# A hybrid attention and convolution layer on eight cores: x3 and x3t transfers in three rooms each, far queries in pairs, and six output blocks in pieces

## The chip, the cores and the metric

The kernel runs as one program on the eight cores of one Trainium2 chip, cores 0 to 3 on one die and 4 to 7 on the other. Every core computes another 256 of the 2048 output rows. The metric is the time of the slowest core in device microseconds (us). A core has TensorE (PE, matmuls), VectorE (DVE), ScalarE (ACT), GpSimd (POOL) and SyncE (SP), which issues most of the DMA transfers. Each engine works through its own list of instructions in order, and waits at semaphores for the others.

## What is computed

One decoder layer, in fp32, on x of 2048 tokens by 1024:

```python
h = x * (1 + scale(c)) + shift(c)
[q, k, v | z_attn | u_x, g_b, g_c | z_conv | g_A, g_B] = h W_in + b_in
# A: three groups of 4 heads of 64, windows (128, dilation 1), (512, 4), (2048, 16), ALiBi,
#    the groups combined by a softmax over their log-sum-exps
y_A = (o * silu(z_attn)) W_pA
y_B = (g_b * conv3(g_c * u_x) * silu(z_conv)) W_pB      # causal depthwise conv of width 3
m   = sigmoid(g_A) * y_A + sigmoid(g_B) * y_B
x   = LayerNorm(alpha * x + gate(c) * (m W_out + b_out))
```

## The kernel before

**Products.** Each operand is split into a high part (a cast) and a low part (what the cast lost), and a product is three matmuls: high with high, low with high, high with low. So each weight tile of 128 x 1024 comes by DMA into `w_raw` (in pairs, 5 pairs of room), ACT casts its high part into one of five homes in `w_hi` (`round_w`, L977), and DVE subtracts to make `w_lo` (`split_w`, L1188). A tile's number in this chain is its split; `SPLIT_AFTER` says behind which item ACT and DVE do it, by when its home comes free (the last use of the tile that had it before) and when its raw pair has come.

**Order.** `plan()` lists the items that PE works through (`SEQ_PE`), and ACT and DVE walk the same list: eight steps of preparing h; the ends of q, k, v; then the fills (q, k, v1, then ux, gc, gb eight times, zc, za, ga, gm), with the attention items placed between them by tables; then `pc0` to `pc7` (the conv projection, L618, L620 and L623, with `cv_hi` and `lr` as the high and low parts of its input), `pa0` to `pa3` (the attention projection), and the output projection `out0` to `out7` (L954). ACT and DVE drain a PSUM bank behind each item. What ACT and DVE do for a split stands behind the item's own work.

**Far attention.** The third group (dilation 16) is done in eight tiles a. The item `S` of a tile (L727) makes its scores from two transfers of x, numbers r = 2a and 2a+1, called x3t in what follows (L565; four rooms). The item `V` (L779) weighs with the same rows in the other layout, x3 (L567; two rooms). SP sorts its transfers by the item that must be done before a room is free. The queries for these tiles, `qt0` to `qt7` (L874), are placed by `QT_AT` behind the fills q0, q1, k0, k1. They use two sets of PSUM banks in turn (score and outp), so qt n waits until ACT (L1084) and DVE (L1359) have drained qt n-2.

**Output.** Contraction block k of the output projection is `out k`. The first blocks are done whole, with all five pieces of the output (512, 512, 512, 256 and 256 columns; two banks of score, two of outp, one of turn). The last `TAIL` blocks are done piece by piece: all of them for the first piece, then for the second, and so on, and DVE takes a piece (`take`) and goes on with the LayerNorm while PE does the next. Each block has three products: high of m with high of W, low of m with high of W (it waits for `m_lo_done`), high of m with low of W (it waits for the split). `merged_lo(i)` on DVE makes m's low part for blocks 2i and 2i+1; the last one, `merged_lo(3)`, stands behind `out0` in the item list, and so behind all splits of the item `pa3` before it.

**The rows of y.** Ahead of the output projection DVE makes alpha * x + gate * b_out in two instructions (L1191, one for each 128 rows) at the item `pc1`.

Of the kernel before, what the change touches and what calls it, by code (L numbers as in the profile page):

```python
# [25 lines left out]
D = 1024  # L26
# [27 lines left out]
GW3 = D  # L54
X3T_ROOM = 4
I3 = OWN // DIL3
# [45 lines left out]

TAIL = 4
PIECES = ((0, 0, 512), (0, 512, 512), (1, 0, 512), (1, 512, 256), (1, 768, 256))
# [5 lines left out]
S_AT = {a: 4 + 2 * a for a in G3_TILES} | dict(zip(PAIRS, PAIRS_AT))  # L110
QT_AT = {0: (0,), 1: (1,), 2: (2, 3, 4), 3: (5, 6, 7)}

# [108 lines left out]
def split_no(t):  # L221
    return SPLITS.index(TILES.index(t))
# [13 lines left out]
SPLIT_AFTER = [-1] * KT  # L236
NOT_SOONER = {KT + 2: POS["q", 2, KA - 1], KT + 4: POS["v2", 2, 0]}
for _s in range(KT, len(SPLITS)):
    SPLIT_AFTER.append(max(LAST_USE[SPLITS[_s - HI]], freed_at(SPLITS[_s] // 2), SPLIT_AFTER[-1], NOT_SOONER.get(_s, -1)))

# [18 lines left out]
UNITS = [u for it in ENDS for u in units_of(it)]  # L259
UNITS_REST = [u for u in UNITS if u.w >= 512]  # L260


# [4 lines left out]
def build(nc, w_all, w_ada_t, xt_ext, x3_t, x3, x_own, cols_h, consts_h, b_out, ln_g, ln_b, out):  # L267
# [4 lines left out]
    with ExitStack() as top:  # L272
# [22 lines left out]
        with ExitStack() as same_place:  # L295
# [17 lines left out]
        gate_w3 = sb("gate_w3", [P, GW3])  # L313
        x3_in = flow[:, 2 * D:4 * D].rearrange("p (r d) -> p r d", r=2)
        x3t_in = [a.rearrange("p (k j) -> p k j", k=KT) for a in
                  (flow[:, 0:D], flow[:, D:2 * D], xr[:].rearrange("p s n -> p (s n)")[:, KT * OWN:KT * OWN + D], gate_w3[:])]
        gate_w = [xr[:].rearrange("p s n -> p (s n)")[:, KT * OWN:KT * OWN + D], gate_w3[:], flow[:, 2 * D:3 * D], flow[:, 3 * D:4 * D]]
# [78 lines left out]
        cols_in, consts_in = sem("cols_in"), sem("consts_in")  # L396
        x3t_sem = [sem(f"x3t_in{r}") for r in range(X3T_ROOM)]
        x3_sem = [sem(f"x3_in{r}") for r in range(2)]
        acc_free = [sem(f"acc_free{b}") for b in range(NACC)]
# [98 lines left out]
        with nc.Block() as block:  # L498
            @block.sync
            def _(sp):  # L500
# [4 lines left out]
                for r in range(DIL3):  # L505
                    jobs.append((POS["S", r // 2 - 2, 0] if r >= X3T_ROOM else POS["v2", 2, 0] if r == 2 else -1, 1, "x3t", r))
                    jobs.append((POS["V", r // 2 - 1, 0] if r >= 2 else POS["q", 0, 0], 2, "x3", r))
                for i in range(KT):
# [39 lines left out]
                for frees, _, what, n in sorted(jobs):  # L548
# [13 lines left out]
                    if what == "x3t":  # L562
                        if n == 2:
                            sp.wait_ge(nat_lo, KT)
                        sp.dma_start(x3t_in[n % X3T_ROOM], x3_t[n]).then_inc(x3t_sem[n % X3T_ROOM], 16)  # L565
                    if what == "x3":
                        sp.dma_start(x3_in[:, n % 2], x3[n]).then_inc(x3_sem[n % 2], 16)  # L567
                    if what == "rows":
# [45 lines left out]
            def _(pe):  # L614
# [101 lines left out]
                def scores_of_far(a):  # L716
                    if a >= 2:
                        pe.wait_ge(biased, a - 1)
                    to = score[:, a % 2]
                    if a == 0:  # L720
                        pe.wait_ge(qt_act, KT)
                        pe.wait_ge(qt_dve, KT)
                    for r in range(2):
                        pe.wait_ge(x3t_sem[(2 * a + r) % X3T_ROOM], 16 * ((2 * a + r) // X3T_ROOM + 1))
                    for k in range(KT):
                        for r in range(2):
                            mm = nc.tensor.matmul(to[r * HEAD:(r + 1) * HEAD, 0:J3], qx[:, k, 2 * a + r], x3t_in[(2 * a + r) % X3T_ROOM][:, k],  # L727
                                                  start=(k == 0), stop=(k == KT - 1), skip_group_check=True)
                    return mm
# [39 lines left out]
                def weigh_far(a):  # L769
# [5 lines left out]
                    for r in range(2):  # L775
                        pe.wait_ge(x3_sem[r], 16 * (a + 1))
                    for half in range(2):
                        for r in range(2):
                            mm = nc.tensor.matmul(outp[r * R3:(r + 1) * R3, half], pt[:, r * R3:(r + 1) * R3],  # L779
                                                  x3_in[:, r, half * 512:(half + 1) * 512], start=True, stop=True,  # L780
                                                  skip_group_check=True)
# [179 lines left out]
            def _(act):  # L961
# [10 lines left out]
                def round_w(s):  # L972
                    t = TILES[SPLITS[s]]
                    wait_raw(act, t)
                    if s >= HI - 1:
                        act.wait_ge(item_done, LAST_USE[SPLITS[max(s - HI, 0)]] + 1)
                    nc.scalar.copy(hi_tile(t), raw_tile(t, w_raw)).then_inc(hi_done, 1)  # L977
# [199 lines left out]
            def _(dve):  # L1177
# [161 lines left out]
                for n, it in enumerate(SEQ_PE):  # L1339
# [103 lines left out]
                    if it.kind == "pc" and it.a == 1:  # L1443
# [3 lines left out]
                        own(tt_op(bo_bc, bo_bc, gate_bc, ALU.mult))  # L1447
                        own_wait()
                        for tt in range(2):
                            own(stt(y[:, tt], y[:, tt], ALPHA, bo_bc, ALU.mult, ALU.add))  # L1450
# [164 lines left out]
```

## Time and profile before

| | us |
|---|---|
| three timed runs | 377.52, 388.93, 390.18 (median 388.93) |
| the profiled execution, its own time | 373.14 |
| its span on the slowest core (7) | 371.3 |
| spans of the eight cores | 369.0, 367.8, 367.3, 370.6, 368.0, 370.1, 367.6, 371.3 |
| PE busy on core 7 | 349.4 (94%) |
| DVE busy | 255.0 (69%) |
| ACT busy | 206.2 (56%) |
| DMA, mean | 228 GB/s |

A span goes from the first to the last instruction of a core. The profile lists for each engine the time it was busy, and for a gap in front of an instruction what released it. A row of the timeline has the start, the duration (of several instructions in a row, their count behind an x), the engine, the line of the kernel, the operation, its output and inputs and their shapes; in brackets stands the idle time ahead of it and what ended it. The granted clock is the share of TensorE's full speed that the chip gave in that stretch.

### The profile page before, as it was taken

The page shows a single profiled execution, that of the slowest core. Times are in us where ns is not written, and L with a number is a line of the kernel's source. Part 1 is how long each engine was busy: PE and PEld are TensorE (multiplying, and loading weights), DVE is VectorE, ACT ScalarE, POOL GpSimd, SP SyncE. Part 2 cuts the span into 40 slices and gives each one's busy share as a digit, 9 for nine tenths or more (in the row PEclk, how much of TensorE's full clock was granted, in tenths as well). Part 3 has the DMA queues.
Part 4 walks back from the last instruction along what each step waited for, and adds up shares of the span by engine and source line. Part 5 has one row for each costly group of instructions (what it writes and reads, how often), then busy time and mean ns, then how long its engine had stood idle before and what let it go on. Part 6 is the DMA issues. An engine that isn't in the chain of part 4 may idle for free.

```text
span 371.3 us, 7336 instructions; the slowest of 8 cores (367.3 to 371.3 us)
## 1 busy us (share of the span) xinstructions
PE 349.4 (94%) x2865; PEld 314.2 (85%) x2865; DVE 255.0 (69%) x468; ACT 206.2 (56%) x355; POOL 9.6 (3%) x13
## 2 busy tenths in 40 slices
PE   7778999989999899999999999999999999899991
PEld 6678889978997679877778698899999999799881
DVE  3886776756954056574877638588998655878867
ACT  2364759668545263454577457968557535532711
POOL 0001220000000000000000000000000000000000
PEclk9999999999999999999999999999999999999997
DMA  7999999987999999845668386446486776953003
GB/s 192 345 335 329 323 308 341 327 281 184 263 260 283 275 297 283 288 159 208 210 195 272 121 257 217 150 150 191 174 277 237 192 233 204 334 200 115 0 1 113
DMA packets 24137, 84.69 MB, mean 228 GB/s; under 512 B 2292, under 2 KB 3236, under 8 KB 23976
## 3 DMA queue, kind: packets, MB, share of 16 engines
q1 hardware_dynamic: 23960, 84.17, 70.9%
q8 instruction: 23, 0.38, 0.4%
q14 instruction: 10, 0.08, 0.1%
q10 hardware_dynamic: 144, 0.07, 0.1%
HBM read 83.15 MB, written 1.08 MB: 227 GB/s over the span
## 4 chain that ended last, share of the span: by engine, by line
PE 58%; DMA 21%; DVE 10%; ACT 4%; issue 3%; SPq 3%; DVEq 0%; ACTq 0%
DMA w_raw<-in_w_all 16%; PE acc L618 13%; PE acc L623 12%; PE acc L620 12%; PE score L727 4%; PE outp L779 3%; PE score L954 3%; DMA flow<-in_x 3%; DMA gate_d<-c_row 2%; PE acc L905 2%; ACT w_hi L977 2%; DVE w_lo L1188 2%; DVE wide L1191 2%; PE outp L804 1%; PE outp L954 1%
## 5 line engine op out<-in xcount | busy, mean ns | idle before, releaser
L1188 DVE TENSOR_TENSOR w_lo<-w_raw,w_hi 128x1024 fp32r<-128x1024 f32 x84 | 101.8, 1223 | 53.6 <-ACT w_hi L977 52.8
L977 ACT CAST w_hi<-w_raw 128x1024 fp32r<-128x1024 f32 x83 | 85.8, 1047 | 56.1 <-DMA w_raw<-in_w_all 29.3
L618 PE MATMUL acc<-h_hi,w_hi 128*128 128x256 f32 (+2 forms) x432 | 64.7, 292 | 0.2 <-ACTq L1114 0.2
L618 PEld LDWEIGHTS acc<-h_hi,w_hi 128*128 128x128 f32 x432 | 55.7, 190 | 8.1 <-issue 6.5
L623 PE MATMUL acc<-h_hi,w_lo 128*128 128x256 f32 (+2 forms) x432 | 61.3, 284 | 0.0
L620 PE MATMUL acc<-h_lo,w_hi 128*128 128x256 f32 (+2 forms) x432 | 61.3, 284 | 0.0
L623 PEld LDWEIGHTS acc<-h_hi,w_lo 128*128 128x128 f32 x432 | 56.3, 191 | 0.0
L620 PEld LDWEIGHTS acc<-h_lo,w_hi 128*128 128x128 f32 x432 | 56.3, 191 | 0.0
L983 ACT ACTIVATE prob<-prob,neg_m 128x128 f32<-128x128 f32 (+2 forms) x24 | 10.9, 454 | 30.8 <-DVE neg_m L1281 30.7
L779 PE MATMUL outp<-flow,prob_t 128*64 128x512 f32 x64 | 15.5, 604 | 1.3 <-DMA flow<-in_x 1.3
L670 PE MATMUL acc<-cv_hi,w_hi 128*128 128x256 f32 x48 | 8.9, 294 | 6.0 <-ACT cv_hi L1025 5.8
L670 PEld LDWEIGHTS acc<-cv_hi,w_hi 128*128 128x128 f32 x48 | 7.2, 188 | 8.3 <-ACT cv_hi L1025 5.4
L1146 ACT ACTIVATE wide<-acc,cols 128x256 f32<-128x256 f32 x16 | 7.6, 473 | 11.2 <-PE acc L623 11.2
L1385 DVE TENSOR_SCALAR wide<-acc,mod 128x128 f32<-128x128 f32 x32 | 10.9, 404 | 2.9 <-PE acc L892 2.9
L1111 ACT ACTIVATE wide<-acc,mod 128x128 f32<-128x128 f32 x32 | 12.0, 454 | 0.1
L1188 DVE TENSOR_TENSOR lr<-xr,cv_hi 128x768 fp32r<-128x768 f32 (+1 forms) x16 | 11.0, 687 | 0.7 <-ACT cv_hi L1025 0.6
L618 PE MATMUL acc<-cv_hi,w_hi 128*128 128x256 f32 x64 | 9.1, 284 | 1.7 <-DVE wide L1188 1.7
L1285 DVE RECIPROCAL rden<-den 128x1 f32<-128x1 f32 x24 | 3.9, 163 | 9.7 <-ACT prob L983 9.4
L611 POOL CAST h_lo<-lr 128x384 fp32r<-128x384 f32 x8 | 9.1, 1139 | 49.4 <-DVE lr L1188 49.4
L989 ACT ACTIVATE prob<-prob,rden 128x128 f32<-128x128 f32 (+2 forms) x24 | 10.0, 448 | 0.2
L779 PEld LDWEIGHTS outp<-flow,prob_t 128*64 128x64 f32 x64 | 4.0, 136 | 7.2 <-issue 5.7
L618 PEld LDWEIGHTS acc<-cv_hi,w_hi 128*128 128x128 f32 x64 | 8.2, 191 | 1.9 <-DVE wide L1188 1.9
(214 smaller groups left out, 617.0 us busy)
## 6 DMA issues: line engine op xcount, KB each, us to landing
w_raw<-in_w_all SPq DMA_DIRECT2D x40, 1024.0 KB, 7.5
flow<-in_x SPq DMA_DIRECT2D x16, 512.0 KB, 5.8
wide<-in_w_ada_t SPq DMA_DIRECT2D x12, 512.0 KB, 13.4
flow<-in_w_ada_t SPq DMA_DIRECT2D x8, 512.0 KB, 11.8
flow<-in_x_t SPq DMA_DIRECT2D x8, 512.0 KB, 7.1
w_raw<-in_w_all SPq DMA_DIRECT2D x7, 512.0 KB, 15.4
xr<-in_xt_ext SPq DMA_DIRECT2D x8, 384.0 KB, 12.9
gate_w<-in_x_t SPq DMA_DIRECT2D x4, 512.0 KB, 8.2
```

Source lines behind the costliest of these rows:

```text
L618: nc.tensor.matmul(to, w[0](k), x[0](k), start=(first and k == 0), stop=False, skip_group_check=True)
L620: nc.tensor.matmul(to, w[0](k), x[1](k), start=False, stop=False, skip_group_check=True)
L623: mm = nc.tensor.matmul(to, w[1](k), x[0](k), start=False, stop=(last and k == n - 1), skip_group_check=True)
L670: return nc.tensor.matmul(to, toks if u.values else w, w if u.values else toks, start=(first_of_bank and k == 0 and step == 0), stop=(k == ...
L727: mm = nc.tensor.matmul(to[r * HEAD:(r + 1) * HEAD, 0:J3], qx[:, k, 2 * a + r], x3t_in[(2 * a + r) % X3T_ROOM][:, k], start=(k == 0), stop ...
L779: mm = nc.tensor.matmul(outp[r * R3:(r + 1) * R3, half], pt[:, r * R3:(r + 1) * R3], x3_in[:, r, half * 512:(half + 1) * 512], start=True, ...
L954: mm = nc.tensor.matmul(y_ps[piece][:, 0:cols_n], toks, (hi, hi, lo)[step][:, first:first + cols_n], start=(k == 0 and step == 0), stop=(k ...
L977: nc.scalar.copy(hi_tile(t), raw_tile(t, w_raw)).then_inc(hi_done, 1)
L983: nc.scalar.activation(p, p, ACT.Exp, bias=neg_m[:, a:a + 1], accum_out=den[:, a:a + 1]).then_inc(exp_done, 1)
L1111: nc.scalar.activation(px_rows(it.a, k), acc[:, BANK_OF[n], k * P:(k + 1) * P], ACT.Identity, scale=mod[:, k:k + 1], bias=mod[:, KT + k:KT ...
L1188: return nc.vector.tensor_tensor(o, a, b, op)
L1385: nc.vector.tensor_scalar(px_rows(it.a, k), src[:, j * P:(j + 1) * P], mod[:, k:k + 1], mod[:, KT + k:KT + k + 1], ALU.mult, ALU.add).then ...
```

## The change

1. **Rooms.** x3t has three rooms instead of four, and the one that it gives up (`gate_w3`) becomes a third room of x3. Transfer r of x3t is now issued when `S` of tile (r - 3) // 2 is done, in place of r // 2 - 2; transfer r of x3 when `V` of tile (r - 3) // 2 is done, in place of r // 2 - 1.
2. **Far queries.** `QT_AT` puts two of them behind each of q0, q1, k0 and k1.
3. **One split later.** Split 14 (ux0's weights) is not done before k0.
4. **y.** Its two instructions go from pc1 to pc3 and pc5, one each.
5. **The output projection.** `TAIL` is 6 instead of 4. The high parts of blocks 5, 6 and 7 get homes in `cv_hi` (two) and `lr` (one), which are free once pc7 is done.

```diff
-X3T_ROOM = 4
+X3_ROOM = 3
...
-TAIL = 4
+TAIL = 6
...
-QT_AT = {0: (0,), 1: (1,), 2: (2, 3, 4), 3: (5, 6, 7)}
+QT_AT = {0: (0, 1), 1: (2, 3), 2: (4, 5), 3: (6, 7)}
...
-NOT_SOONER = {KT + 2: POS["q", 2, KA - 1], KT + 4: POS["v2", 2, 0]}
+NOT_SOONER = {KT + 2: POS["q", 2, KA - 1], KT + 4: POS["v2", 2, 0], KT + 6: POS["k", 0, 0]}
 for _s in range(KT, len(SPLITS)):
-    SPLIT_AFTER.append(max(LAST_USE[SPLITS[_s - HI]], freed_at(SPLITS[_s] // 2), SPLIT_AFTER[-1], NOT_SOONER.get(_s, -1)))
+    _home_free = POS["pc", KT - 1, 0] if TILES[SPLITS[_s]] in (("out", 5), ("out", 6), ("out", 7)) else LAST_USE[SPLITS[_s - HI]]
+    SPLIT_AFTER.append(max(_home_free, freed_at(SPLITS[_s] // 2), SPLIT_AFTER[-1], NOT_SOONER.get(_s, -1)))
...
+LATE_HOMES = {SPLITS.index(TILES.index(("out", n))): n - 5 for n in (5, 6, 7)}
...
-        x3_in = flow[:, 2 * D:4 * D].rearrange("p (r d) -> p r d", r=2)
+        x3_in = [flow[:, 2 * D:3 * D], flow[:, 3 * D:4 * D], gate_w3[:]]
         x3t_in = [a.rearrange("p (k j) -> p k j", k=KT) for a in
-                  (flow[:, 0:D], flow[:, D:2 * D], xr[:].rearrange("p s n -> p (s n)")[:, KT * OWN:KT * OWN + D], gate_w3[:])]
+                  (flow[:, 0:D], flow[:, D:2 * D], xr[:].rearrange("p s n -> p (s n)")[:, KT * OWN:KT * OWN + D])]
...
+        homes = [a.rearrange("p s n -> p (s n)")[:, first:first + D] for a, first in ((cv_hi[:], 0), (cv_hi[:], D), (lr[:], 0))]
+
         def hi_tile(t):
+            if split_no(t) in LATE_HOMES:
+                return homes[LATE_HOMES[split_no(t)]]
             return w_hi[:, split_no(t) % HI]
...
-                    jobs.append((POS["S", r // 2 - 2, 0] if r >= X3T_ROOM else POS["v2", 2, 0] if r == 2 else -1, 1, "x3t", r))
-                    jobs.append((POS["V", r // 2 - 1, 0] if r >= 2 else POS["q", 0, 0], 2, "x3", r))
+                    jobs.append((POS["S", (r - X3_ROOM) // 2, 0] if r >= X3_ROOM else POS["v2", 2, 0] if r == 2 else -1, 1, "x3t", r))
+                    jobs.append((POS["V", (r - X3_ROOM) // 2, 0] if r >= X3_ROOM else POS["q", 0, 0], 2, "x3", r))
...
-                    if s >= HI - 1:
+                    if s in LATE_HOMES:
+                        wait_item(act, "pc", KT - 1, 0)
+                    elif s >= HI - 1:
                         act.wait_ge(item_done, LAST_USE[SPLITS[max(s - HI, 0)]] + 1)
...
-                        own_wait()
-                        for tt in range(2):
+                    for tt in range(2):
+                        if it.kind == "pc" and it.a == 3 + 2 * tt:
+                            own_wait()
                             own(stt(y[:, tt], y[:, tt], ALPHA, bo_bc, ALU.mult, ALU.add))
```

The lines move by 8 (SP, PE) or 10 (ACT, DVE), so that L618 before is L626 after; the rows below have each kernel's own.

**PE, around the second fill.** Before, behind q0 and qt0, PE has q1 (L618, L620 and L623 with 256 columns), qt1 (into outp) and then k0 (384 columns):

```order
L618 MATMUL acc<-h_hi,w_hi 128x256 x8
L620 MATMUL acc<-h_lo,w_hi 128x256 x8
L623 MATMUL acc<-h_hi,w_lo 128x256 x8
L874 MATMUL outp<-o_hi,w_hi 128x256 x2
L874 MATMUL outp<-o_hi,w_lo 128x256 x2
L874 MATMUL outp<-o_lo,w_hi 128x256 x2
L874 MATMUL outp<-o_hi,w_hi 128x256 x2
L874 MATMUL outp<-o_hi,w_lo 128x256 x2
L874 MATMUL outp<-o_lo,w_hi 128x256 x2
L618 MATMUL acc<-h_hi,w_hi 128x384 x8
L620 MATMUL acc<-h_lo,w_hi 128x384 x8
L623 MATMUL acc<-h_hi,w_lo 128x384 x8
```

After, qt1 stands ahead of these rows, and q1 (L626, L628 and L631) is followed by qt2 (into score) and qt3 (into outp):

```order
L626 MATMUL acc<-h_hi,w_hi 128x256 x8
L628 MATMUL acc<-h_lo,w_hi 128x256 x8
L631 MATMUL acc<-h_hi,w_lo 128x256 x8
L882 MATMUL score<-o_hi,w_hi 128x256 x2
L882 MATMUL score<-o_hi,w_lo 128x256 x2
L882 MATMUL score<-o_lo,w_hi 128x256 x2
L882 MATMUL score<-o_hi,w_hi 128x256 x2
L882 MATMUL score<-o_hi,w_lo 128x256 x2
L882 MATMUL score<-o_lo,w_hi 128x256 x2
L882 MATMUL outp<-o_hi,w_hi 128x256 x2
L882 MATMUL outp<-o_hi,w_lo 128x256 x2
L882 MATMUL outp<-o_lo,w_hi 128x256 x2
```

So qt2 now comes right behind q1, and k0, which stood between qt1 and qt2, behind qt3.

**SP's queue, around the first far tiles.** L520 are weight pairs, L565 x3t, L567 x3. Before, x3t 4 and 5 (into `flow`) are issued behind S0, 6 and 7 (into `xr` and `gate_w`) behind S1, 8 and 9 behind S2, x3 2 and 3 behind V0:

```order
L520 DMA w_raw<-in_w_all 128x2x1024 x3
L565 DMA flow<-in_x_t 128x1024 x2
L520 DMA w_raw<-in_w_all 128x2x1024
L565 DMA xr<-in_x_t 128x1024
L565 DMA gate_w<-in_x_t 128x1024
L520 DMA w_raw<-in_w_all 128x2x1024
L565 DMA flow<-in_x_t 128x1024 x2
L520 DMA w_raw<-in_w_all 128x2x1024
L567 DMA flow<-in_x 128x1024 x2
```

After, x3t 3 and 4 are issued behind S0, 5 and 6 (into `xr` and `flow`) behind S1, 7 and 8 behind S2, x3 3 and 4 behind V0:

```order
L528 DMA w_raw<-in_w_all 128x2x1024 x3
L573 DMA flow<-in_x_t 128x1024 x2
L528 DMA w_raw<-in_w_all 128x2x1024
L573 DMA xr<-in_x_t 128x1024
L573 DMA flow<-in_x_t 128x1024
L528 DMA w_raw<-in_w_all 128x2x1024
L573 DMA flow<-in_x_t 128x1024
L573 DMA xr<-in_x_t 128x1024
L528 DMA w_raw<-in_w_all 128x2x1024
L575 DMA flow<-in_x 128x1024 x2
```

So each S is followed by the transfer for the second half of the next S and the first half of the one after it, where before it was followed by both halves of the next but one.

**DVE, the last splits.** Before, behind the third low part of m (h_lo) DVE has two splits, the fourth low part, and then three splits, the last row being the first take:

```order
L1188 TENSOR_TENSOR wide<-acc,wide 128x512
L1188 TENSOR_TENSOR wide<-wide 128x512
L1188 TENSOR_TENSOR h_lo<-wide,h_hi 128x2x256
L1188 TENSOR_TENSOR w_lo<-w_raw,w_hi 128x1024 x2
L1188 TENSOR_TENSOR h_lo<-wide,h_hi 128x2x256
L1188 TENSOR_TENSOR w_lo<-w_raw,w_hi 128x1024 x3
L1188 TENSOR_TENSOR wide<-score,wide 128x512
```

After, the splits of blocks 5 to 7 (from cv_hi and lr) stand ahead of the fourth low part:

```order
L1198 TENSOR_TENSOR wide<-acc,wide 128x512
L1198 TENSOR_TENSOR wide<-wide 128x512
L1198 TENSOR_TENSOR h_lo<-wide,h_hi 128x2x256
L1198 TENSOR_TENSOR w_lo<-w_raw,w_hi 128x1024 x2
L1198 TENSOR_TENSOR w_lo<-w_raw,cv_hi 128x1024 x2
L1198 TENSOR_TENSOR w_lo<-w_raw,lr 128x1024
L1198 TENSOR_TENSOR h_lo<-wide,h_hi 128x2x256
L1198 TENSOR_TENSOR wide<-score,wide 128x512
```

The three splits have moved from behind the low part of blocks 6 and 7 to ahead of it.

## Rows read from the trace of the kernel before

**Rows 1.** The page, busy time, share of the span and instructions of each engine.

```profile
PE 349.4 (94%) x2865; PEld 314.2 (85%) x2865; DVE 255.0 (69%) x468; ACT 206.2 (56%) x355; POOL 9.6 (3%) x13
```

**Rows 2.** The cores: span from first to last instruction, mean granted clock.

```profile
core 0: 369.0 us, clock 0.991
...
core 3: 370.6 us, clock 0.989
...
core 5: 370.1 us, clock 0.986
...
core 7: 371.3 us, clock 0.994
```

**Rows 3.** PE's waits, core 7: waiter, releaser, us in total, times, longest.

```profile
PE outp L874 <- issue: 1.3, 1, 1.3
PE outp L874 <- ACT wide L1084: 0.7, 1, 0.7
```

**Rows 4.** PE's waits, the first row of core 0, the others of core 3.

```profile
PE outp L874 <- issue: 0.5, 1, 0.5
...
PE acc L618 <- DVE wide L1188: 1.9, 1, 1.9
PE outp L874 <- issue: 0.8, 1, 0.8
```

**Rows 5.** Timeline, core 7, at the second fill: start, us, instruction, count.

```profile
71.52 1.66 PE L618 MATMUL acc<-h_hi,w_hi 128*128 128x384 f32 x8
...
71.88 1.15 DVE L1359 TENSOR_SCALAR wide<-score,mod 128x256 f32<-128x256 f32 x2
```

**Rows 6.** Landings: x3t issued at 92.8; x3t at 100.6; x3 at 113.5.

```profile
DMA to landing us min/median/max: 5.6/6.1/6.7
...
DMA to landing us min/median/max: 6.6/7.1/7.7
...
DMA to landing us min/median/max: 9.9/10.3/10.8
```

**Rows 7.** Timeline of PE, core 7: first row of S1, S2, V1.

```profile
98.56 0.32 PE L727 MATMUL score<-xr,wide 128*64 128x128 f32 x1
...
106.48 1.97 PE L727 MATMUL score<-flow,wide 128*64 128x128 f32 x32
...
124.82 1.94 PE L779 MATMUL outp<-flow,prob_t 128*64 128x512 f32 x8 [1.33 <-DMA flow<-in_x]
```

**Rows 8.** Timeline of DVE and PE, core 7, at pc4.

```profile
321.17 2.36 DVE L1191 SCALAR_TENSOR_TENSOR wide<-wide 128x1024 f32<-128x1024 f32 x2
...
323.92 1.22 PE L618 MATMUL acc<-cv_hi,w_hi 128*128 128x256 f32 x8 [1.69 <-DVE wide L1188]
```

**Rows 9.** Timeline of PE, core 7: start of out2, start of the pieces.

```profile
346.85 0.63 PE L954 MATMUL score<-w_hi,h_hi 128*128 128x512 f32 x2
...
352.41 0.40 PE L954 MATMUL score<-w_hi,h_hi 128*128 128x512 f32 x1
```

**Rows 10.** Timeline of DVE, core 7, at the last splits.

```profile
346.79 2.36 DVE L1188 TENSOR_TENSOR w_lo<-w_raw,w_hi 128x1024 fp32r<-128x1024 f32 x2 [1.03 <-ACT w_hi L977]
349.06 0.69 DVE L1188 TENSOR_TENSOR h_lo<-wide,h_hi 128x512 fp32r<-128x512 f32 x1
349.67 3.49 DVE L1188 TENSOR_TENSOR w_lo<-w_raw,w_hi 128x1024 fp32r<-128x1024 f32 x3
```

**Rows 11.** Timeline of PE and DVE, core 7: last matmul, last take.

```profile
363.35 0.28 PE L954 MATMUL turn<-w_lo,h_hi 128*128 128x256 f32 x1
...
364.18 0.42 DVE L1188 TENSOR_TENSOR wide<-turn,wide 128x256 f32<-128x256 f32 x1
```

**Rows 12.** Core 5: PE's timeline; windows (us, engines' busy time, granted clock, DMA, GB/s).

```profile
78.82 0.39 PE L874 MATMUL outp<-o_hi,w_hi 64*128 64x256 f32 x2 [2.24 <-issue]
...
80.00:82.00 2.00, 2.00 (x15) 1.78 (x13) 1.73 (x4) 1.77 (x4) 0.00 (x0) 0.50 0.86 297
82.00:84.00 2.00, 2.00 (x10) 2.00 (x9) 0.39 (x1) 0.42 (x1) 0.00 (x0) 0.67 0.37 150
```

More of the change, by code:

```diff
@@ L396, in build @@
         cols_in, consts_in = sem("cols_in"), sem("consts_in")
-        x3t_sem = [sem(f"x3t_in{r}") for r in range(X3T_ROOM)]
-        x3_sem = [sem(f"x3_in{r}") for r in range(2)]
+        x3t_sem = [sem(f"x3t_in{r}") for r in range(X3_ROOM)]
+        x3_sem = [sem(f"x3_in{r}") for r in range(X3_ROOM)]
         acc_free = [sem(f"acc_free{b}") for b in range(NACC)]
@@ L564, in _ @@
                             sp.wait_ge(nat_lo, KT)
-                        sp.dma_start(x3t_in[n % X3T_ROOM], x3_t[n]).then_inc(x3t_sem[n % X3T_ROOM], 16)
+                        sp.dma_start(x3t_in[n % X3_ROOM], x3_t[n]).then_inc(x3t_sem[n % X3_ROOM], 16)
                     if what == "x3":
-                        sp.dma_start(x3_in[:, n % 2], x3[n]).then_inc(x3_sem[n % 2], 16)
+                        sp.dma_start(x3_in[n % X3_ROOM], x3[n]).then_inc(x3_sem[n % X3_ROOM], 16)
                     if what == "rows":
@@ L723, in scores_of_far @@
                     for r in range(2):
-                        pe.wait_ge(x3t_sem[(2 * a + r) % X3T_ROOM], 16 * ((2 * a + r) // X3T_ROOM + 1))
+                        pe.wait_ge(x3t_sem[(2 * a + r) % X3_ROOM], 16 * ((2 * a + r) // X3_ROOM + 1))
                     for k in range(KT):
                         for r in range(2):
-                            mm = nc.tensor.matmul(to[r * HEAD:(r + 1) * HEAD, 0:J3], qx[:, k, 2 * a + r], x3t_in[(2 * a + r) % X3T_ROOM][:, k],
+                            mm = nc.tensor.matmul(to[r * HEAD:(r + 1) * HEAD, 0:J3], qx[:, k, 2 * a + r], x3t_in[(2 * a + r) % X3_ROOM][:, k],
                                                   start=(k == 0), stop=(k == KT - 1), skip_group_check=True)
@@ L775, in weigh_far @@
                     for r in range(2):
-                        pe.wait_ge(x3_sem[r], 16 * (a + 1))
+                        pe.wait_ge(x3_sem[(2 * a + r) % X3_ROOM], 16 * ((2 * a + r) // X3_ROOM + 1))
                     for half in range(2):
@@ L779, in weigh_far @@
                             mm = nc.tensor.matmul(outp[r * R3:(r + 1) * R3, half], pt[:, r * R3:(r + 1) * R3],
-                                                  x3_in[:, r, half * 512:(half + 1) * 512], start=True, stop=True,
+                                                  x3_in[(2 * a + r) % X3_ROOM][:, half * 512:(half + 1) * 512], start=True, stop=True,
                                                   skip_group_check=True)
```

## The prediction

> **What bounds the kernel now.** I read the page first, then the cores, PE's waits on four cores, and the timeline at the places that the diff touches. The page gives PE 349.4 of 371.3 us [rows 1], so the span is PE's matmuls plus the few moments in which PE waits, and an edit counts only by what it does to those waits or to what follows the last matmul. The slowest core is 7, but core 3 is 0.7 us behind it, core 5 is 1.2 and core 0 is 2.3 [rows 2]: whatever only core 7 gains soon stops counting. The diff touches three sorts of wait on core 7: the far queries' L874 for 1.3 and 0.7 us [rows 3], one V tile for 1.33 [rows 7], one pc tile for 1.69 [rows 8]. Core 0 has neither of the last two and only 0.5 of the first, core 3 has the pc wait and 0.8 of the first [rows 4]; the 0.7 is the same on every core. So at best 4 to 5 us can go on core 7, and the first thing to ask is which new waits stand on all cores.
>
> **y's two instructions (to pc3 and pc5).** In DVE's order they stand ahead of the product that frees pc's bank and take 2.36 us; PE's pc4 then waits 1.69 [rows 8]. Moved apart by two items, each (half, 1.2 us) lies in DVE's idle time. The bank comes free near 321.6 instead of 323.9, and PE would be there at 322.2: **−1.7** on core 7, −1.9 on core 3, nothing on core 0. If DVE had no idle time there, one of them would cost at most its 1.2.
>
> **x3 in three rooms.** V1 needs transfers 2 and 3. Today both are issued at 113.5, after V0; the first lands 9.9 us later, at 123.4, the second at 124.7, and PE waits from 123.5 to 124.82 [rows 6, 7]. Transfer 2 now goes at q0 and 3 is the first after V0, so it lands about when PE comes: **−1.3** on core 7 alone. If it landed like the second (10.8 us) nothing would be gained.
>
> **x3t in three rooms instead of four.** This pays for it. A transfer that S(a+1) reads is now issued only when S(a) is done. From S0's end (92.7) to S1 are 5.8 us, from S1's end (100.5) to S2 5.9 [rows 7]; behind S2 a V tile stands in every gap, which makes them longer. The x3t transfers issued at just these two moments landed after 5.6 us and after 6.6 at the quickest [rows 6]. By these S1 waits 0, at most 0.8, and S2 0.7. I take 0.5 and 0.7, **+1.2** on core 7. Bounds: 0 with 5.6 at both places; 8.0 if both take the 9.9 us of the x3 transfer [rows 6], (92.7 + 9.9 − 98.6) + (100.5 + 9.9 − 106.5). I take the low side because the rows come from the same queue, size and moment. SP's weight pairs pass by one transfer sooner at the start, and PE waits for no weights there, so that counts nothing. What stands behind a late S on PE is the next item, and its softmax on ACT and DVE, which has slack.
>
> **The far queries in pairs.** The score bank of qt0 is drained by ACT, then by DVE, whose 1.15 us start at 71.88, behind a w_lo, and end at 73.03. In PE's row qt2 used to follow k0; now it follows q01 and comes to this bank at 71.52 [rows 5]: a new wait of 1.5, with qt3 and k0 queued behind it and ACT's and DVE's drains waiting for those. It takes the place of 1.3 + 0.7 = 2.0 on core 7 (**−0.5**), of 0.5 + 0.7 on core 0 (**+0.3**), of 0.8 + 0.7 on core 3 (0) [rows 3, 4] and of 2.24 + 0.7 on core 5 (−1.4) [rows 12]. The later pairs are 4 us of k apart and wait for nothing. Between 0 (bank drained by ACT alone) and 2.2 (core 5's) I take 1.5. Moving ux0's split behind k0 hides under the same k0 and k1 matmuls.
>
> **Six blocks in pieces.** This term decides. Blocks 0 and 1 stay whole and end at 346.85 as now. Before, blocks 2 and 3 take 5.56 us more, and the pieces begin at 352.41 [rows 9]: a block is 2.78, its quarter of 512 columns 0.695. In the new order the first piece begins at 346.85 and reaches block k after (k − 2) × 0.695 us. Its second product needs m's low part, its third the weight's. DVE makes these. Before: two w_lo from 346.79 to 349.15, m's last low part at 349.06 for 0.69, then three w_lo in 3.49 [rows 10]. Now all five w_lo stand ahead of that low part, since the casts no longer wait for blocks 0 to 2 to leave their homes. DVE is in order, so:
> - w_lo 2 is done at 349.15, PE wants it at 348.70 (block 4, third product): 0.45.
> - w_lo 3 is done at 350.28, PE, by then 0.45 late, wants it at 349.85: 0.43.
> - five w_lo end at 346.79 + 2.36 + 3.49 − 0.1 = 352.5 and m's low part for blocks 6 and 7 at 353.2; PE, now 0.88 late, wants it at 350.74: 2.45.
>
> Sum **+3.3**. Every core has the same spacing, so all pay. Queued behind the wait on PE are all the other pieces, and for them wait DVE's takes and the LayerNorm, so it goes straight to the end. ACT is not in it: it casts in less time than DVE's 1.16 us for a w_lo. Bounds: 0 if the low part were made first, 4.0 if another 0.7 us of DVE's work came between. The homes in cv_hi and lr are free from pc7 on, some 10 us before those casts, and the seven weight transfers are the same; both count nothing. If cv_hi were late the casts would wait, and PE would wait with them, one for one.
>
> **The end.** The last matmul ends at 363.63 and its result is taken at 364.18, since DVE is still busy with the piece before [rows 11]. Each piece now holds six blocks instead of four and lasts half as long again, so DVE has caught up: **−0.5** (bounds 0 and 0.55).
>
> **What a wait of PE costs beyond itself.** On core 5 PE stood still for 2.24 us until 78.82, and then, fully busy, was granted 0.50 in 80 to 82 and 0.67 in 82 to 84, the first the lower of its two levels, 1.2 of 2.4 GHz [rows 12]. The work of 4 us took 1.0 + 0.67 us longer: 1.7. Over the eight cores 8 of 14 waits of PE of about this length were followed by such a fall. So the new 2.45 gets 1.7 behind it, with the chance that this gives.
> [...]
>
> **The sum.** Core 7: 371.3 − 1.7 − 1.3 − 0.5 + 1.2 + 3.3 − 0.5 = 371.8. Core 0: 369.0 + 0.3 + 3.3 − 0.5 = 372.1. Core 3: 370.6 − 1.9 + 2.8 = 371.5. Core 5: 370.1 − 1.4 + 2.8 = 371.5, and 1.7 less if its fall at 78.82 goes with the wait. So core 0 now ends last, at 372.1, and the gains of core 7 vanish behind it. With the clock's 1.7 that is 373.8, and with the 1.84 us that the profiled run has around its span (373.14 − 371.3) 375.6: 2.5 us, 0.7%, above the profiled 373.1.
> The three runs shown took 377.5, 388.9 and 390.2, 4 to 17 us above the profiled one. I put the 2.5 on the lowest of them: **380**.
>
> **Rivals**, at the level of the profiled run:
> - The pieces wait and the clock falls, as summed: 375.6. Chance 0.50.
> - The pieces wait, the clock stays: 373.9. For it: 6 of the 14 like waits cost no clock. 0.25.
> - The change does what it says, no wait in the pieces: it needs m's last low part before the fourth w_lo, and DVE's order speaks against it. Core 0: 369.0 + 0.3 − 0.5 = 368.8, or 370.6. 0.10.
> - Slower by over 2%: x3t's transfers land late. At 9.9 us S1 and S2 wait 8.0 instead of 1.2, so core 7 comes to 378.6, with the clock 380.3, and the run to 382.1, +2.4%. It decides from a landing of 9.2 on, where the two waits sum to 6.5. Against it stand 5.6 and 6.6; for it the 9.9 and 10.8 of the same queue 13 us later. 0.10.
> - Faster by over 2% would need 7.5 us; all waits that the edits can take away are 1.7 + 1.3 + 2.0 + 0.5 = 5.5. With what else I may have missed, 0.05.
>
> A measurement of this kernel tells about 2% from no change. Slower: the 0.10, and a little of the first case if the clock stays low longer, 0.12; faster 0.05; same 0.83. The likeliest case's own range is 373.5 to 377.5 in the profiled run. The runs shown are spread more than any case: the range goes from the third rival at the profiled level, 371, to the highest run plus 2.5, 393.
>
> **What would show it.** In the changed profile: PE's pieces of blocks 6 and 7 with an idle time of about 2.4 us released by DVE's h_lo, and a slice with a granted clock of 0.5 behind it; five w_lo in one row on DVE ahead of that h_lo; no wait at pc4 and V1; the second far query pair waiting about 1.5; S1 and S2 waiting under 1 each; the last take right behind the last matmul. I am wrong if DVE makes the low part earlier, if S1 or S2 wait 3 us and more, or if core 7 is still last by 2 us.

## The result, and the profile after

| | before | after |
|---|---|---|
| runs | 22 | 22 |
| median, us | 375.89 | 379.19 |
| lowest, us | 373.45 | 376.07 |
| ratio after to before | | 1.0083 (95% interval 1.0063 to 1.0104) |
| span of the profiled execution, slowest core, us | 371.3 (core 7) | 377.5 (core 5) |

The change makes the kernel 0.8% slower, some 3.1 us. The number on record, 380, lies 0.8 us from the median after, and the range holds it; but set beside the median shown then (388.93 of three runs) the same number says 2.3% faster, and that is the wrong way. The ratio leaves out disturbed runs, 6 of the 22 before and 7 of the 22 after, which the medians in the table include; two of the three runs shown then were such ones, and even the third, 377.52, stands above the median of 22.

The cores after, to be set beside [rows 2]:

```profile
core 0: 373.1 us, clock 0.983
...
core 3: 373.1 us, clock 0.985
...
core 5: 377.5 us, clock 0.979
...
core 7: 375.7 us, clock 0.983
```

Every core is slower, not one alone, and every core has a lower mean clock. PE's waits on core 7, the columns as in [rows 3]:

```profile
PE score L962 <- DVE h_lo L1198: 2.1, 1, 2.1
PE score L882 <- ACT wide L1094: 1.7, 1, 1.7
...
PE score L962 <- DVE w_lo L1198: 0.3, 2, 0.2
...
PE score L735 <- DMA flow<-in_x_t: 0.2, 1, 0.2
```

The waits of V1 and of pc4 [rows 7, 8] are gone from core 7. Two new ones stand there, and they stand with the same size (2.1 and 1.6 to 1.7) on all eight cores. The last row is x3t's; on core 5 it is 0.7 and on core 1 1.4, the most. One core, 4, still has a pc wait (1.3).

The output projection of core 7, PE:

```profile
350.60 0.40 PE L962 MATMUL score<-cv_hi,h_hi 128*128 128x512 f32 x1
353.13 0.80 PE L962 MATMUL score<-cv_hi,h_lo 128*128 128x512 f32 x1 [2.14 <-DVE h_lo L1198]
353.73 0.63 PE L962 MATMUL score<-w_lo,h_hi 128*128 128x512 f32 x1
...
356.53 0.40 PE L962 MATMUL score<-w_hi,h_hi 128*128 128x512 f32 x1
```

and DVE at the same place, which answers to [rows 10]:

```profile
346.71 2.36 DVE L1198 TENSOR_TENSOR w_lo<-w_raw,w_hi 128x1024 fp32r<-128x1024 f32 x2 [1.03 <-ACT w_hi L987]
348.99 2.35 DVE L1198 TENSOR_TENSOR w_lo<-w_raw,cv_hi 128x1024 fp32r<-128x1024 f32 x2
351.26 1.22 DVE L1198 TENSOR_TENSOR w_lo<-w_raw,lr 128x1024 fp32r<-128x1024 f32 x1
352.39 0.68 DVE L1198 TENSOR_TENSOR h_lo<-wide,h_hi 128x512 fp32r<-128x512 f32 x1
```

Five w_lo in a row, the low part of m behind them, done at 353.07, and PE goes on at 353.13. Block 6's first product (350.60) then took 0.40 us, the ones behind the wait 0.63: the windows of core 7, and of core 1 for the same stretch (us, busy time of PE, PEld, DVE, ACT and POOL, granted clock, DMA share, GB/s), show why:

```profile
354.00:356.00 2.00, 2.00 (x6) 1.52 (x6) 0.22 (x1) 0.00 (x0) 0.00 (x0) 0.50 0.00 0
...
354.00:356.00 2.00, 2.00 (x9) 1.66 (x10) 0.54 (x1) 0.00 (x0) 0.00 (x0) 1.00 0.00 0
```

Core 7 (first row) does six matmuls at the lower level of the clock while core 1 does nine. Core 1 has the same wait of 2.14 us; it is the only core of eight whose clock stayed.

The far queries on core 7, PE, ACT and DVE, beside [rows 5]:

```profile
75.21 0.39 PE L882 MATMUL score<-o_hi,w_hi 64*128 64x256 f32 x2 [1.66 <-ACT wide L1094]
...
76.54 0.47 PE L882 MATMUL outp<-o_lo,w_hi 64*128 64x256 f32 x2
...
71.54 1.05 ACT L987 CAST w_hi<-w_raw 128x1024 fp32r<-128x1024 f32 x1 [0.18 <-ACT q L1063]
72.50 1.18 ACT L1094 ACTIVATE wide<-score,mod 128x256 f32<-128x256 f32 x2
...
72.63 1.23 DVE L1198 TENSOR_TENSOR w_lo<-w_raw,w_hi 128x1024 fp32r<-128x1024 f32 x1 [0.38 <-ACT w_hi L987]
73.89 1.12 DVE L1369 TENSOR_SCALAR wide<-score,mod 128x256 f32<-128x256 f32 x2
```

The drains of qt0 stand behind the cast and the subtraction of a split, and end at 73.7 and 75.0. They are no later than before: DVE's drain starts 5.2 us behind the first far query in both kernels. What is new is that PE comes back to their bank sooner. Here too the matmuls grow behind the wait, from 0.28 us to 0.47, and the window of core 7 behind it shows the lower level of the clock:

```profile
77.00:79.00 2.00, 2.00 (x11) 1.78 (x9) 1.51 (x3) 1.59 (x3) 0.00 (x0) 0.50 1.04 356
```

The end, which answers to [rows 11]:

```profile
368.23 0.28 PE L962 MATMUL turn<-w_lo,h_hi 128*128 128x256 f32 x1
...
368.54 0.42 DVE L1198 TENSOR_TENSOR wide<-turn,wide 128x256 f32<-128x256 f32 x1 [1.02 <-PE turn L962]
```

Now DVE waits for the last product, where before the product waited for DVE.

Four points of PE's timeline cut each core's span into stretches that can be compared: the first matmul of the far queries, the first of ux0 (its shape is 128 x 258), the first of out0, and the end of the last matmul. The stretches are differences of these times, in us; the second row of a pair has the range over the cores.

| stretch | before, mean | after, mean |
|---|---|---|
| start to the far queries | 66.8 | 67.8 |
| | 66.3 to 68.1 | 66.4 to 70.0 |
| far queries to ux0 | 21.1 | 21.2 |
| | 20.2 to 23.4 | 20.4 to 22.1 |
| ux0 to out0 | 251.0 | 251.0 |
| | 250.2 to 253.6 | 250.2 to 252.5 |
| out0 to the last matmul | 22.34 | 27.3 |
| | all eight | 25.8 to 28.5 |
| last matmul to the end | 7.7 | 7.3 |
| | 7.7 | 7.2 to 7.7 |

The loss is in one stretch: out0 to the last matmul, 5.0 us in the mean and 3.5 to 6.2 on the single cores. The stretch up to the far queries differs by up to 3.6 us from core to core (66.4 to 70.0 after). Its mean is 66.2 to 66.8 in the experiments below, also in those that keep the changed kernel's start, so the 67.8 is not the change's doing. The profiled execution after happens to have a long one, on core 5 above all, and the one before, 373.14, lies below all 22 timed runs; so the two profiled executions differ by 6.2 us, where the timed runs differ by some 3.

### The profile page after: what moved, and what is told of

The parts are those of the page before. It is cut to its first block, busy times and chain, and to the rows that moved or that the text cites. A ratio compares the mean times of both kernels' runs of the same rounds, so it can differ in the third digit from the quotient of the medians.

```text
span 377.5 us, 7344 instructions; the slowest of 8 cores (371.9 to 377.5 us)
## 1 busy us (share of the span) xinstructions
PE 354.3 (94%) x2865; PEld 318.1 (84%) x2865; DVE 254.8 (67%) x468; ACT 206.5 (55%) x355; POOL 11.7 (3%) x13
## 4 chain that ended last, share of the span: by engine, by line
PE 70%; DMA 9%; DVE 9%; ACT 6%; issue 3%; SPq 2%; DVEq 0%; ACTq 0%
PE acc L626 15%; PE acc L631 14%; PE acc L628 14%; DMA w_raw<-in_w_all 8%; PE score L735 4%; PE outp L787 3%; DVE w_lo L1198 2%; PE acc L678 2%; ACT w_hi L987 2%; PE acc L913 2%; PE score L962 2%; DMA flow<-in_x_t 2%; PE outp L962 2%; DVE wide L1198 2%; PE outp L678 1%
## 5 line engine op out<-in xcount | busy, mean ns | idle before, releaser
L1198 DVE TENSOR_TENSOR w_lo<-w_raw,w_hi 128x1024 fp32r<-128x1024 f32 x81 | 98.3, 1223 | 58.7 <-ACT w_hi L987 57.9
L987 ACT CAST w_hi<-w_raw 128x1024 fp32r<-128x1024 f32 x80 | 83.0, 1048 | 53.3 <-DMA w_raw<-in_w_all 28.3
L626 PE MATMUL acc<-h_hi,w_hi 128*128 128x256 f32 (+2 forms) x432 | 66.0, 296 | 0.2 <-ACTq L1124 0.2
L626 PEld LDWEIGHTS acc<-h_hi,w_hi 128*128 128x128 f32 x432 | 56.8, 192 | 8.2 <-issue 6.7
L628 PE MATMUL acc<-h_lo,w_hi 128*128 128x256 f32 (+2 forms) x432 | 61.4, 285 | 0.0
L631 PE MATMUL acc<-h_hi,w_lo 128*128 128x256 f32 (+2 forms) x432 | 61.4, 284 | 0.0
L628 PEld LDWEIGHTS acc<-h_lo,w_hi 128*128 128x128 f32 x432 | 56.5, 191 | 0.0
L631 PEld LDWEIGHTS acc<-h_hi,w_lo 128*128 128x128 f32 x432 | 56.3, 191 | 0.0
L678 PE MATMUL acc<-cv_hi,w_hi 128*128 128x256 f32 x48 | 9.2, 302 | 7.7 <-ACT cv_hi L1035 4.9
L678 PEld LDWEIGHTS acc<-cv_hi,w_hi 128*128 128x128 f32 x48 | 7.8, 200 | 9.6 <-ACT cv_hi L1035 5.5
L735 PE MATMUL score<-flow,wide 128*64 128x128 f32 x176 | 15.7, 276 | 0.0
L735 PEld LDWEIGHTS score<-flow,wide 128*64 128x64 f32 x176 | 13.8, 137 | 0.8 <-issue 0.5
L619 POOL CAST h_lo<-lr 128x384 fp32r<-128x384 f32 x8 | 11.1, 1392 | 50.2 <-DVE lr L1198 50.2
L1180 ACT ACTIVATE wide<-wide,nmu 128x1024 f32<-128x1024 f32 x2 | 2.3, 1151 | 16.1 <-DVE nmu L1505 16.1
L735 PE MATMUL score<-xr,wide 128*64 128x128 f32 x80 | 9.8, 275 | 0.7 <-DMA flow<-in_x_t 0.7
```

The lines of the kernel that those rows point to most:

```text
L619: nc.gpsimd.tensor_copy(natural(h_lo[:, k]), late(lr[:, k % X_ROOM], P - PART // DIL2)).then_inc(nat_lo, 1)
L626: nc.tensor.matmul(to, w[0](k), x[0](k), start=(first and k == 0), stop=False, skip_group_check=True)
L628: nc.tensor.matmul(to, w[0](k), x[1](k), start=False, stop=False, skip_group_check=True)
L631: mm = nc.tensor.matmul(to, w[1](k), x[0](k), start=False, stop=(last and k == n - 1), skip_group_check=True)
L678: return nc.tensor.matmul(to, toks if u.values else w, w if u.values else toks, start=(first_of_bank and k == 0 and step == 0), stop=(k == ...
L1198: return nc.vector.tensor_tensor(o, a, b, op)
```

## The experiments

All ratios are to the kernel before on the same chip. Its median is 371.8 to 372.4 us in these comparisons and was 375.9 in that of the result, so ratios from different comparisons can be set against each other only roughly. "Low part" is m's last low part, "the changed kernel" the one of the diff.

**1. Low part ahead of the splits.** One edit to the changed kernel:

```diff
                         if it.a:
                             merged_lo(it.a - 1)
-                    if n == POS["out", 0, WHOLE_K]:
-                        merged_lo(KT // 2 - 1)
+                        if it.a == KT // 2 - 1:
+                            merged_lo(it.a)
```

> The changed kernel with one edit: DVE makes m's last low part at pa3, ahead of the five splits. Theory 1 (the changed kernel lost its time in the pieces): PE's 2.1 us wait for h_lo and the fall of the clock behind it (about 1.7 us) go, so the ratio to the kernel before falls from 1.008 by about 0.010, to 0.998 (0.995 to 1.001). Rival (the loss lies elsewhere, in the far queries' new wait or in the start of the program, and the pieces' wait is hidden by the tail): the ratio stays at 1.006 or more.

Measured: 1.0013 (0.9989 to 1.0038). The rival falls: the wait for h_lo and the fall of the clock are gone on all eight cores, and out0 to the last matmul takes 24.31 us on each of them. DVE of core 7 now makes the low part (the second of the two h_lo) ahead of the five w_lo:

```profile
342.18 1.46 DVE L1198 TENSOR_TENSOR h_lo<-wide,h_hi 128x512 fp32r<-128x512 f32 x2
343.90 2.36 DVE L1198 TENSOR_TENSOR w_lo<-w_raw,w_hi 128x1024 fp32r<-128x1024 f32 x2 [0.26 <-ACT w_hi L987]
```

The stretch is 3.0 less than the mean after, but still 2.0 more than before, and the ratio stays just above the range of 0.995 to 1.001 that was expected.

**2. Split 13 behind the far queries qt0 and qt1.** One edit to the changed kernel:

```diff
-NOT_SOONER = {KT + 2: POS["q", 2, KA - 1], KT + 4: POS["v2", 2, 0], KT + 6: POS["k", 0, 0]}
+NOT_SOONER = {KT + 2: POS["q", 2, KA - 1], KT + 4: POS["v2", 2, 0], KT + 5: POS["qt", 1, 1], KT + 6: POS["k", 0, 0]}
```

> The changed kernel with one edit: split 13 (k1's weights) is done behind the far queries qt0 and qt1 instead of behind q0, so that its cast and subtraction no longer stand ahead of the drains of qt0. Theory 1 (the wait of 1.7 us at qt2, and the clock's fall that followed it on four of eight cores, are the second part of the loss): the wait goes to 0.3 us or less, and the ratio to the kernel before falls from 1.008 to about 1.002 (1.000 to 1.005). Rival (the drains are late whatever stands ahead of them): the wait stays over 1 us and the ratio stays within 0.002 of 1.008.

Measured: 1.0042 (1.0021 to 1.0064). PE's wait at the far queries is at most 0.3 on every core, and the stretch from them to ux0 takes 18.9 to 19.3 us, where it was 20.4 without and 21.9 with the clock's fall. So the wait came from the split's work that stood ahead of the drains.

**3. Both edits,** those of experiments 1 and 2, in the changed kernel.

> The two edits together (low part ahead of the splits, split 13 behind qt1). If the two losses are independent they add: 1.008 less 0.010 less 0.006, about 0.992 (0.988 to 0.996), faster than the kernel before. If they share one cause, or another core's start then sets the end: 0.996 to 1.000.

Measured: 0.9961 (0.9942 to 0.9981). The two losses add, as far as intervals of some 0.002 tell: from 1.0083 (of the result's comparison) the first edit alone takes 0.0070 and the second 0.0041, together 0.0111, and both at once take 0.0122. That it is not 0.992 is again the 2.0 us that experiment 1 left, which PE's idle times show poorly, here on core 0:

```profile
343.33 0.50 PE L962 MATMUL score<-w_lo,h_hi 128*128 128x512 f32 x1 [0.17 <-DVE w_lo L1198]
343.66 0.40 PE L962 MATMUL score<-cv_hi,h_hi 128*128 128x512 f32 x1
343.90 0.40 PE L962 MATMUL score<-cv_hi,h_lo 128*128 128x512 f32 x1
344.46 0.50 PE L962 MATMUL score<-w_lo,h_hi 128*128 128x512 f32 x1 [0.17 <-DVE w_lo L1198]
344.80 0.39 PE L962 MATMUL score<-cv_hi,h_hi 128*128 128x512 f32 x1
```

A block of the first piece now takes 344.46 − 343.33 = 1.13 us, DVE's time for a w_lo, in place of 0.69. The idle column shows 0.17 for a block, since matmuls overlap; the starts lose 0.44. Four such blocks and a little are the 2.0 us, of which the waits list only 0.7.

**4. PE kept busy in the wait.** In the changed kernel eight matmuls into an unused bank stand ahead of the wait for h_lo; nothing reads them.

```diff
                             if step == 1:
+                                if k == KT - 2 and it.b == 0:
+                                    for _ in range(8):
+                                        nc.tensor.matmul(acc[:, 0], m_hi[:, k, 0:P], hi[:, 0:512], start=True, stop=True, skip_group_check=True)
                                 pe.wait_ge(m_lo_done, k // 2 + 1)
```

> The changed kernel with one edit: eight matmuls of 512 columns into an unused bank stand on PE ahead of the wait for h_lo in the first piece (their result is read by nothing). Theory 1 (the wait costs its 2.1 us and a fall of the clock of about 1.7 us besides): the low part comes as late as before and PE goes on at the same moment, but the granted clock stays at 1.0 behind it; the ratio falls from 1.008 to about 1.004. Rival (the clock falls for another reason than PE standing still, or its fall costs nothing at the end): the clock still falls in that stretch, or the ratio stays within 0.002 of 1.008.

Measured: 1.0051 (1.0024 to 1.0079). PE of core 7:

```profile
347.76 2.02 PE L958 MATMUL acc<-cv_hi,h_hi 128*128 128x512 f32 x8
350.07 0.50 PE L965 MATMUL score<-cv_hi,h_lo 128*128 128x512 f32 x1 [0.29 <-DVE h_lo L1201]
350.42 0.40 PE L965 MATMUL score<-w_lo,h_hi 128*128 128x512 f32 x1
350.65 0.39 PE L965 MATMUL score<-lr,h_hi 128*128 128x512 f32 x1
```

and the window behind it:

```profile
350.00:352.00 2.00, 1.93 (x8) 1.61 (x9) 0.37 (x2) 0.00 (x0) 0.00 (x0) 1.00 0.00 0
```

The low part is as late as ever and PE goes on when it comes, but the matmuls keep their 0.39 and the clock its 1.00. Out0 to the last matmul takes 25.80 to 25.85 on all eight cores, as on core 1 of the changed kernel (25.83), where the clock stayed by itself. The seven others of that run take 27.2 to 27.5, one 28.5. So the waits of the pieces cost 3.5 us over the 22.34 of before, and the clock 1.4 to 1.7 more, once 2.7.

**5. Four blocks in pieces.** One number of the changed kernel, the rest stays:

```diff
-TAIL = 6
+TAIL = 4
```

> The changed kernel with one number back: four blocks in pieces instead of six (the homes and the order of the splits stay). Theory 1 (six blocks bring PE to m's last low part 5.6 us sooner than DVE's order can make it): PE now comes to it behind the five splits, no wait in the pieces and no fall of the clock there, only the 0.5 us at the end lost again; ratio to the kernel before 0.999 (0.997 to 1.002). Rival (the five splits or the homes cost, not the number of pieces): 1.006 or more.

Measured: 0.9991 (0.9969 to 1.0013), with 22.34 us from out0 to the last matmul on all cores. The five splits and the homes cost nothing that can be told as long as PE comes to them 5.6 us later; the number of blocks in pieces is what brings them onto PE's path.

**6. The last part alone.** The kernel before with `TAIL = 6`, the three homes and their splits (the lines of the diff on `_home_free`, `LATE_HOMES`, `homes`, `hi_tile` and `round_w`):

```diff
-TAIL = 4
+TAIL = 6
...
+    _home_free = POS["pc", KT - 1, 0] if TILES[SPLITS[_s]] in (("out", 5), ("out", 6), ("out", 7)) else LAST_USE[SPLITS[_s - HI]]
...
+            if split_no(t) in LATE_HOMES:
+                return homes[LATE_HOMES[split_no(t)]]
```

> The kernel before with the last part of the change alone: six blocks in pieces and the three homes in the conv's place. Theory 1: the wait of 2.1 us for h_lo and 0.3 for w_lo on every core, the clock's fall on most, 0.5 won at the end; ratio 1.008 (1.006 to 1.011), as much as the whole change. Rival (the tail's wait costs only with the change's other parts): 1.003 or less.

Measured: 1.0143 (1.0099 to 1.0188), more than expected and a larger ratio than that of the whole change. Its pieces are those of the changed kernel: h_lo 2.1 on all cores, 25.8 us without and 27.4 with the fall of the clock, once 28.6. The two ratios would leave a gain of 0.6% to the rest of the change, but that is not shown. Their intervals overlap, they come from different comparisons, and the median of this run, 378.62 us, is no longer than the 379.19 of the whole change; it is the kernel before that took 371.80 here and 375.89 there. Experiment 5, the change without its six blocks in pieces, gives the rest 0.1%, not told from none. In this run the pc wait stands on three cores (0.7, 1.2 and 2.6 us), where the changed kernel has it on one.

**7. y alone.** The kernel before with y's two instructions at pc3 and pc5.

```diff
-                        own_wait()
-                        for tt in range(2):
+                    for tt in range(2):
+                        if it.kind == "pc" and it.a == 3 + 2 * tt:
+                            own_wait()
                             own(stt(y[:, tt], y[:, tt], ALPHA, bo_bc, ALU.mult, ALU.add))
```

> The kernel before with y's two instructions at pc3 and pc5, nothing else. By the prediction the pc wait of 1.7 to 1.9 us goes on the cores that have it (two of eight in the profile), so the slowest core gains between nothing and 1.7: ratio 0.998 (0.996 to 1.000). Rival (the instructions delay the drains of pc3 and pc5 instead): the wait comes back two or four tiles later and the ratio is 1.000 or more.

Measured: 0.9978 (0.9954 to 1.0002), as expected, with an interval that still touches 1. One core of eight keeps a pc wait (0.9).

**8. The rooms alone.** The kernel before with three rooms each for x3t and x3 (all lines of the diff with `X3_ROOM`, `x3_in` and `x3t_in`):

```diff
-X3T_ROOM = 4
+X3_ROOM = 3
...
+        x3_in = [flow[:, 2 * D:3 * D], flow[:, 3 * D:4 * D], gate_w3[:]]
```

> The kernel before with three rooms each for x3t and x3, nothing else. By the prediction 0 to 1.3 us are won at V1 and 0 to 1.5 lost at S1 and S2, on different cores: ratio 1.000 (0.998 to 1.003). Rival (x3t's transfers land late, in 9 us and more): S1 and S2 wait 3 us and more on some core, ratio over 1.008.

Measured: 0.9987 (0.9966 to 1.0007). No core waits for x3t, so the rival falls. But the far queries wait less as well: in place of the 0.5 to 2.2 us that PE waited ahead of qt3, seven cores have one wait of 0.6 to 0.7 at the next query (the eighth keeps 1.4), and the stretch to ux0 is down from a mean of 21.1 us to 20.3. ACT of core 7 before, and then in this run:

```profile
74.63 1.05 ACT L977 CAST w_hi<-w_raw 128x1024 fp32r<-128x1024 f32 x1 [2.71 <-DMA w_raw<-in_w_all]
...
71.40 1.05 ACT L977 CAST w_hi<-w_raw 128x1024 fp32r<-128x1024 f32 x1 [0.17 <-DMA w_raw<-in_w_all]
72.36 1.21 ACT L1084 ACTIVATE wide<-outp,mod 128x256 f32<-128x256 f32 x2
```

ACT stood for 2.71 us at a cast whose weights were not there, with the drain of a far query queued behind it. With one x3t transfer less ahead of them at the start, the cast starts 5.5 us after the first far query instead of 8.0.

**9 to 12. From the two mendings, one thing taken away at a time.** All four on one chip: both mendings with the rooms of before (four and two); with `TAIL = 4`; with the low part first but the far queries and split 14 in the order of before; and both mendings once more. Against the kernel with both mendings, the second and the third are

```diff
-TAIL = 6
+TAIL = 4
```

```diff
-NOT_SOONER = {KT + 2: POS["q", 2, KA - 1], KT + 4: POS["v2", 2, 0], KT + 5: POS["qt", 1, 1], KT + 6: POS["k", 0, 0]}
+NOT_SOONER = {KT + 2: POS["q", 2, KA - 1], KT + 4: POS["v2", 2, 0]}
-QT_AT = {0: (0, 1), 1: (2, 3), 2: (4, 5), 3: (6, 7)}
+QT_AT = {0: (0,), 1: (1,), 2: (2, 3, 4), 3: (5, 6, 7)}
```

and the first takes back the lines of experiment 8.

> The kernel with both mendings (low part ahead of the splits, split 13 behind qt1), and the rooms of x3t and x3 as before the change (four and two). Theory 1: with split 13 out of the way nothing at the far queries hangs on the third weight pair any more, so the rooms are worth only V1's 0 to 1.3 us less S1's and S2's 0 to 1.4: the same as with the new rooms, within 0.002 of 0.996. Rival (the rooms' main effect is the weight pair that lands sooner): 0.999 or more.

> The kernel with both mendings, and four blocks in pieces instead of six. By the prediction's term for the end six blocks are worth 0.5 us; the four waits for w_lo of 0.17 that six blocks still have take 0.7 back. So this one should be the same as with six, 0.995 to 0.997. Rival (the end gains more than 0.5, since DVE's backlog before the last take is larger): 0.998 or more.

> The kernel with the low part ahead of the splits, and the far queries and split 14 in the order from before the change. With the new rooms the weights come sooner, and the far queries then wait twice 0.7 us, as in the run of the rooms alone, in place of 1.7 once: 0.998 to 1.000, between the low part alone (1.001) and both mendings (0.996). Rival (with four waits of 0.7 or with the 1.3 of the kernel before): 1.001 or more.

> The kernel with both mendings once more, beside the three runs that each take one thing from it, on the same chip. Expected as on the first chip: 0.996 (0.994 to 0.998), no wait of PE over 0.7 us behind the first 60 us. If the first ratio was luck of the chip: 0.999 or more.

| both mendings, and | ratio | interval |
|---|---|---|
| nothing else | 0.9943 | 0.9920 to 0.9965 |
| the old rooms | 0.9957 | 0.9935 to 0.9979 |
| four blocks in pieces | 0.9909 | 0.9877 to 0.9941 |
| (low part only) the old far queries | 0.9975 | 0.9953 to 0.9997 |

The first ratio (0.9961 in experiment 3) was no luck, though x3t's wait came to 0.8 and 1.1 on two cores, over the 0.7 expected. The rooms make no difference that can be told once split 13 is out of the way: theory 1 of that run stands. The old order of the far queries costs about 0.3%; each core then waits twice 0.7 there, and the stretch to ux0 takes 20.15 us instead of 18.9. So the pairs win only once split 13 is out of their way: with it in the way, in experiment 1, the stretch took 20.4 us, and 21.9 on the core whose clock fell.

The run with four blocks went past what either theory gave it. PE's first rows of the pieces on core 0, with no wait in front of any:

```profile
347.47 0.40 PE L962 MATMUL score<-w_hi,h_hi 128*128 128x512 f32 x1
347.71 0.40 PE L962 MATMUL score<-w_hi,h_lo 128*128 128x512 f32 x1
347.94 0.39 PE L962 MATMUL score<-w_lo,h_hi 128*128 128x512 f32 x1
348.17 0.40 PE L962 MATMUL score<-cv_hi,h_hi 128*128 128x512 f32 x1
```

My expectation had taken the 0.7 us of the listed waits for the price of six blocks. It is the 2.0 of experiment 3: out0 to the last matmul is 22.34 us here and 24.31 with six, and the end takes some 0.5 more (7.7 to 7.2 us on most cores), so that four are about 1.5 us better, as measured (368.91 to 370.37). This version is the fastest: 0.9% faster than the kernel before and some 1.7% faster than the changed kernel, the latter an estimate from two ratios of different comparisons.

## Why the prediction was wrong

- **The number's level: the step that failed.** The sum gave 2.5 us more than the profiled execution, and the median went up by 3.3. But "I put the 2.5 on the lowest of them: 380" put a rise of 0.7% on a base that three runs with a spread of 13 us did not give, and 380 stands below their median of 388.93: a number that says faster, under a text that argued slower. With 22 runs the base is 375.9, 2.8 above the profiled 373.1, and the same sum gives 378.4. The ratio that the sum gave, 1.007 of whatever level the kernel before has, is inside the measured interval; the level was not to be had from the three runs. That 380 lies within 0.8 us of the median after is luck: its base, 377.52, was 1.6 too high and its rise 0.8 too low.
- **Six blocks in pieces: held.** Predicted 0.45 + 0.43 + 2.45 = 3.3 us; on the core whose clock stayed the stretch grew by 25.83 − 22.34 = 3.5. The order of DVE, its two kinds of row and PE's 0.695 us for a block were enough. As PE's view lists it, the wait is 2.14 + 0.34; the rest is in the starts.
- **The clock behind the wait: held, with its chance.** Predicted 1.7 at 2 in 3; measured 1.4 to 1.7 (once 2.7) on 7 of 8 cores after; over the three profiles that have this wait (after, experiments 2 and 6) it fell on 16 of 24 cores. Experiment 4 shows that it is the standing still: the same lateness with a busy PE loses no clock on any core. The Trainium skill ("TensorE: Matmul & The Clock Gate", section "Why this matters for your kernels") advises against idle gaps of TensorE between bursts of matmuls from a certain length on. The waits here, 2.14 us, are shorter than that, so by its rule the pieces would cost 3.5 us and no more; the measured 4.9 to 6.2 on seven cores, with the granted clock of 0.50 on core 7, decide against it.
- **The far queries: half.** Predicted a new wait of 1.5 in place of what was there; measured 1.6 to 1.7 on all cores. What I left out is the clock behind this wait: it fell on four of eight cores (0.50 on core 7, above) and the stretch took 21.9 us there instead of 20.4. The price of a wait of PE was written beside one of the two new waits and not beside the other.
- **The weights: missed.** "PE waits for no weights there, so that counts nothing": PE did not, but ACT did, 2.71 us on core 7, and PE's qt3 waited 1.3 us for the drain that stood behind ACT's cast (experiment 8). That is why the rooms alone shorten the far queries' stretch; the ratio of that run, 0.9987, is not told from 1.
- **y, x3, x3t, the end: near.** V1's wait and pc4's are gone on core 7, whose stretch from ux0 to out0 fell from 253.6 to 250.6 us, by the 1.7 + 1.3 of the sum. But pc's wait remains on one core of eight, x3t costs 0 to 1.4 against 1.2 taken for core 7 (0.2 there), and the mean of that stretch over the cores stayed at 251.0. The end gave 0.4 of the 0.5.
- **Which core ends last: missed.** It was taken from one execution. Core 0, expected last at 372.1 and 373.8 with the clock's fall, ended at 373.1. Core 5, put at 371.5 and 373.2 with the fall, ended at 377.5, and the profiled execution took 379.33 us, past the 373.5 to 377.5 that the prediction gave for it. The start alone varies by more (66.4 to 70.0 us after, 70.0 on core 5) than the differences that I weighed between cores 0, 3, 5 and 7.

## What to carry to other kernels

Where work is brought forward on the engine that bounds, ask in what order the feeding engines make what it needs; here one subtraction that stood behind three more instructions than before cost most of 5 us, and 3 of them came back when it alone was moved. Count a new standstill of TensorE with the clock behind it, at every place where one arises, and filler matmuls can hold the clock where the wait itself can't go. State a change as a ratio to the level of the execution whose rows made the sum, and take no level from three runs that differ by 13 us.

## What the runs showed that I had not expected

- PE's list of waits can show a third of a loss. At 1.13 us a block in place of 0.69, PE loses 2.0 us over the first piece and the list has 0.7, since the recorded duration of a matmul overlaps the next; the distance between the starts tells it.
- A ratio carries the level of its own comparison. The last part alone stands at 1.0143 and the whole change at 1.0083, while their medians are 378.62 and 379.19 us: the kernel before differed, 371.80 and 375.89.
- A wait of 1.66 us on PE was followed by the lower clock too, on four of eight cores; the same instructions in the same place kept it on the others, with waits that agree to 0.1 us.
